# A transformer block with a gated delta rule: another order of the rounds, the decay scalars, the lanes and the output norm

## The edit

In the prefix stage the rounds of a block are cut into three lists: its lanes, the first 13 slots of its rounds (`body`) and the rest (`end`). The lanes are woven into the next block's key and value projections, together with the `end` of the block before; half of the adaLN and fold steps go there too. `body` is woven into the rest of that block's work. In the first full block the lanes run with the later part of the other projections. The decay scalars are cut into more steps (`scal3`), the lane step of size 8 into two, and the silus of the value convolution come before the logarithm of `sumsq`, in full blocks also before `scal0`. In full blocks the scaling of the output norm becomes a step of its own (`o_x`), which `norm_later` moves behind some later steps with matmuls.

```diff
--- before.py
+++ after.py
@@ -349,9 +349,12 @@
 
             seq = [("base", b)] + [(s, b, lvl) for lvl in range(4, 7) for s in ("merge_y", "merge_t")]
             seq += [("st_p", b), ("st_v", b), ("st_s", b)] + ([("st_o", b)] if full(b) else [])
-            out = [("gap",)] * 5 + [("lane", b, i) for i in range(4)] + [("lane_out", b), ("gap",), ("gap",), ("lane_T", b)]
+            out = [("gap",)] * 5 + [("lane", b, i) for i in range(5)] + [("lane_out", b), ("gap",), ("gap",), ("lane_T", b)]
             out += [("gap",)] * (6 if full(b) else 4)
+            lanes, out = out, []
             for slot in range(len(seq) + skew * 3):
+                if slot == 13 and not full(b):
+                    body, out = out, []
                 for c in range(NT):
                     i = slot - skew * c
                     if 0 <= i < len(seq):
@@ -359,18 +362,19 @@
                         out.append((s[0], s[1], c) + s[2:])
                     elif full(b):
                         out.append(("gap",))
-            return out
+            return (lanes, out + [("gap",)] * 8) if full(b) else (lanes, body, out)
 
         def prep_steps(b):
 
-            out = [("scal0", b)]
+            out = [] if full(b) else [("scal0", b)]
             for t in ((1, 0) if full(b) else (1,)):
                 for h in range(4):
                     out += [("conv_k", b, t, h)] + ([("ksq", b, t, h - 1)] if h else [])
                 out += [("ksq", b, t, 3)]
             k = [("k_tok", b, c) for c in range(NT)]
-            v_ = [("conv_v", b, c) for c in range(NT)]
-            out += [("scal1", b), v_[0], ("sumsq", b), v_[1], k[0], ("scal2", b), v_[2], k[1], v_[3], k[2], k[3]]
+            out += [("conv_v", b, c) for c in range(NT)] + ([("scal0", b)] if full(b) else [])
+            gap = [("gap",)] * 2 if full(b) else []
+            out += [("sumsq", b), k[0]] + gap + [("scal1", b), k[1]] + gap + [("scal2", b), k[2], ("scal3", b, 0), k[3], ("scal3", b, 1)] + gap
             dec = [("rows", b)]
             for c in range(NT):
                 dec += [("decay", b, c)]
@@ -412,15 +416,35 @@
             out += [("ffn_down", b, 0, G, tt) for G in range(3) for tt in range(NT)]
             for tt in range(NT):
                 out += [("ffn_down", b, 1, 0, tt)] + ([("final", b, tt - 1)] if tt else []) + [("ffn_down", b, 1, 1, tt)]
-                out += ([("final_x", b, tt - 1)] if tt else []) + [("ffn_down", b, 1, 2, tt)]
+                out += [("ffn_down", b, 1, 2, tt)] + ([("final_x", b, tt - 1)] if tt else [])
             return out + [("final", b, 3)]
+
+        def norm_later(steps):
+
+            out, owed, n = [], None, 0
+            for s in steps:
+                takes = 2 if s[0] == "merge_t" else 1 if s[0] in ("merge_y", "st_p", "st_v", "st_s", "st_o", "norm_T") else 0
+                if owed and (n + takes > 2 or s[0] in ("st_o", "o_T")):
+                    out.append(owed)
+                    owed = None
+                out.append(s)
+                if owed:
+                    n += takes
+                    if s[0] in ("ffn_g", "ffn_u", "ffn_down", "proj"):
+                        dense += 1
+                        if dense == 2:
+                            out.append(owed)
+                            owed = None
+                if s[0] == "st_o":
+                    owed, n, dense = ("o_x",) + s[1:], 0, 0
+            return out + ([owed] if owed else [])
 
         def order():
             yield ("setup",)
             yield from weave([("ada_load", 0), ("ada_load", 1)] + [s for j in range(4) for s in (("ada", j), ("ada_x", j), ("ada_load", j + 2))][:-1], norm_steps(0, 0)[0])
             yield ("mod_pp", 0)
             yield from norm_steps(0, 0)[1]
-            late = []
+            late, tail = [], []
             for b in range(NB):
                 nxt_n, nxt_T = norm_steps(b + 1, 0) if b + 1 < NB else ([], [])
                 prep, dec = prep_steps(b)
@@ -430,8 +454,14 @@
                     if NADA - 1 in ada_of[b]:
                         extra.insert(2 * len(ada_of[b]), ("mod_pp", 1))
                     rest = proj_rest(b) if b == LP else []
-                    A = weave(proj_kv(b) + rest + prep, extra, casts, nxt_n + [("gap",)]) + weave(nxt_T, dec)
-                    A = weave(A, late) if late else A
+                    if late:
+                        lanes, body, end = late
+                        n = len(extra) // 4 * 2
+                        A = weave(proj_kv(b), extra[:n], casts[:3], weave(lanes, tail), nxt_n[:2])
+                        tail = end
+                        A += weave(weave(rest + prep, extra[n:], casts[3:], nxt_n[2:] + [("gap",)]) + weave(nxt_T, dec), body)
+                    else:
+                        A = weave(proj_kv(b) + rest + prep, extra, casts, nxt_n + [("gap",)]) + weave(nxt_T, dec)
                     for j in ada_of[b]:
                         A.insert(A.index(("ada", j)) + 3, ("ada_x", j))
                     yield from A
@@ -439,9 +469,13 @@
                     continue
                 first = b == nblk_pre
                 if first:
-                    A = proj_kv(b) + weave(proj_rest(b), prep + dec)
-                    yield from weave(A, late)
-                    yield from weave(chunk_steps(b, 3), nxt_n + nxt_T + proj_kv(b + 1))
+                    lanes, body, end = late
+                    yield from weave(proj_kv(b), weave(lanes, tail))
+                    rest = proj_rest(b)
+                    yield from weave(weave(rest[:10], prep + dec), body + end)
+                    lanes, late = chunk_steps(b, 3)
+                    yield from weave(rest[10:], lanes)
+                    yield from norm_later(weave(late, nxt_n + nxt_T + proj_kv(b + 1)))
                     late = []
                     continue
                 p = b - 1
@@ -451,7 +485,7 @@
                 yield from op[:2] + [n2[0], op[2], n2[1], n2[4], op[3], n2[2], n2[5], n2[3], n2[6]]
                 rest = proj_rest(b)
                 yield from weave(rest[:2] + [n2[7]] + rest[2:-4] + n2T + rest[-4:], prep + dec)
-                yield from weave(ffn_steps(p), chunk_steps(b, 3), [("gap",)] * 2 + nxt_n + [("gap",)] + nxt_T + [("gap",)] * 4)
+                yield from norm_later(weave(ffn_steps(p), sum(chunk_steps(b, 3), []), [("gap",)] * 2 + nxt_n + [("gap",)] + nxt_T + [("gap",)] * 4))
                 late = [("final_x", p, 3)]
             p = NB - 1
             ld, op = out_steps(p)
@@ -1302,8 +1336,7 @@
 
             def scal2(b):
                 gc, gl, lk = sc[:, 192:208], sc[:, 208:224], sc[:, LK]
-                ex, V, R1 = sc[:, EXI], sc[:, CV], sc[:, CR]
-                n = 48 if full(b) else 32
+                ex, V = sc[:, EXI], sc[:, CV]
                 dve.wait_ge(*scd.at(b, "gl"))
                 dve.wait_ge(*sca.at(b, "lk"))
                 if b:
@@ -1320,6 +1353,10 @@
                     dve.tensor_copy(out=V[:, 32:48], in_=gc)
                 dve.wait_ge(*scd.at(b, "b"))
                 dve.tensor_tensor(out=ex[:, 32:48], in0=V[:, 16:32], in1=gl, op=ALU.add).then_inc(*scd.tick(b, "V"))
+
+            def scal3(b, piece):
+                V, R1 = sc[:, CV], sc[:, CR]
+                n = 48 if full(b) else 32
                 dve.wait_ge(*scd.at(b, "V"))
                 if b:
                     dve.wait_ge(*rows_mm.at(b - 1))
@@ -1330,11 +1367,13 @@
                 def as3(a):
                     return a[:, 0:n].rearrange("p (a b) -> p a b", a=n // 16)
 
-                dve.tensor_copy(out=part(0), in_=as3(V)).then_inc(*scd.tick(b, "h1"))
-                dve.wait_ge(*scd.at(b, "h1"))
-                dve.tensor_tensor(out=as3(R1), in0=as3(V), in1=part(0), op=ALU.subtract).then_inc(*scd.tick(b, "r1"))
-                dve.wait_ge(*scd.at(b, "r1"))
-                dve.tensor_copy(out=part(1), in_=as3(R1)).then_inc(*scd.tick(b, "h2"))
+                if piece == 0:
+                    dve.tensor_copy(out=part(0), in_=as3(V)).then_inc(*scd.tick(b, "h1"))
+                    dve.wait_ge(*scd.at(b, "h1"))
+                    dve.tensor_tensor(out=as3(R1), in0=as3(V), in1=part(0), op=ALU.subtract).then_inc(*scd.tick(b, "r1"))
+                    dve.wait_ge(*scd.at(b, "r1"))
+                    dve.tensor_copy(out=part(1), in_=as3(R1)).then_inc(*scd.tick(b, "h2"))
+                    return
                 dve.wait_ge(*scd.at(b, "h2"))
                 dve.tensor_tensor(out=as3(R1), in0=as3(R1), in1=part(1), op=ALU.subtract).then_inc(*scd.tick(b, "r2"))
                 dve.wait_ge(*scd.at(b, "r2"))
@@ -1401,9 +1440,10 @@
                     dve.tensor_tensor(out=at(lane_Z[:], 32, [68, 4], [16, 2], [1, 2]), in0=at(pr, 0, [4, 4], [2, 2], [1, 2]),
                                       in1=at(pr, 16, [4, 4], [2, 2], [1, 2]), op=ALU.add).then_inc(*lane_dve.tick(b, 2, 4))
                     dve.wait_ge(*lane_dve.at(b, 2, 4))
+                if i in (1, 2, 3):
+                    n = 4 if i == 1 else 8
```

(12 more changed lines are left out.)

## The computation

```python
def chunked_gated_delta_rule(q, k, v, g, beta):          # chunks of CHUNK tokens
    g = jnp.cumsum(blocks(g), axis=-1)
    decay = jnp.exp(jnp.where(causal, g[..., :, None] - g[..., None, :], -jnp.inf))
    k_beta = k * beta[..., None]
    lower = jnp.where(strict, jnp.einsum('bhncd,bhnsd->bhncs', k_beta, k) * decay, 0.0)
    tri = lower + jnp.eye(CHUNK, dtype=f32)
    rhs = jnp.concatenate([v * beta[..., None], k_beta * jnp.exp(g)[..., None]], axis=-1)
    sol = lax.linalg.triangular_solve(tri, rhs, left_side=True, lower=True, unit_diagonal=True)
    ...
    def step(state, inp):
        attn_c, u_c, w_c, q_c, k_c, gl_c = inp
        v_new = u_c - jnp.einsum('bhck,bhkv->bhcv', w_c, state)
        o_c = jnp.einsum('bhck,bhkv->bhcv', q_c, state) + jnp.einsum('bhcs,bhsv->bhcv', attn_c, v_new)
        state = state * jnp.exp(gl_c)[..., None, None] + jnp.einsum('bhck,bhcv->bhkv', k_c, v_new)
        return state, o_c
    ...

def reference(x, c, ...):
    mod = c_act @ w_ada[layer] + b_ada[layer]
    h = adaln(x, g_norm_mix[layer], shift_m, scale_m)
    p = h @ w_in[layer]
    gate_b, gate_c, h_conv, q, k, v, z, a, bt = jnp.split(p, split_at, axis=-1)
    ya = rms_norm(gate_b * causal_depthwise_conv(gate_c * h_conv, conv_w_mix[layer]) ...)
    q, k, v = jnp.split(jax.nn.silu(causal_depthwise_conv([q, k, v], conv_w_qkv[layer])), ...)
    q, k = l2_normalize(heads(q)), l2_normalize(heads(k))
    beta = jax.nn.sigmoid(bt)
    g_dec = -jnp.exp(a_log[layer]) * jax.nn.softplus(a + dt_bias[layer])
    o = chunked_gated_delta_rule(q, k, v, g_dec, beta)
    yb = rms_norm(o, g_dn_out[layer]) * jax.nn.silu(z)
    x = x + gate_m * (jnp.concatenate([ya, yb], axis=-1) @ w_out[layer])
    h = adaln(x, g_norm_ffn[layer], shift_f, scale_f)
    gt, up = jnp.split(h @ w_gate_up[layer], 2, axis=-1)
    x = x + gate_f * ((jax.nn.silu(gt) * up) @ w_down[layer])
    return adaln(x, g_norm_final, shift_o, scale_o)
```

## The kernel as it stood

| what | value |
|---|---|
| time, median of 3 runs | 2911.03 us (2831.21 to 2951.54) |
| the profiled execution | 2831.02 us, span of its slowest core 2829.6 us |
| PE busy | 2420.8 us (86%), x15809 |
| DVE busy | 1336.8 us (47%) |
| ACT busy | 928.2 us (33%) |
| POOL busy | 568.0 us (20%) |
| chain that ended last | PE 61%, DVE 11%, issue 8%, DMA 7%, ACT 5% |

### Its profile

The page is one execution under the profiler, slowest core; times in us unless marked ns, Lnnn a source line. Parts: engine busy times, 40 slices in busy tenths (PEclk is TensorE's granted clock), DMA queues, the critical chain, the costliest instruction groups (busy, mean ns, idle before and its releaser), DMA issues.

```text
span 2829.6 us, 49275 instructions; the slowest of 8 cores (2799.3 to 2829.6 us)
## 1 busy us (share of the span) xinstructions
PE 2420.8 (86%) x15809; PEld 1326.0 (47%) x16040; DVE 1336.8 (47%) x2659; ACT 928.2 (33%) x1513; POOL 568.0 (20%) x803
## 2 busy tenths in 40 slices
PE   4878777866695699998989989898998989999898
PEld 1444444444453454445545444454544444454443
DVE  2245665566555634534543453454345345434522
ACT  0423343344433252234225223422522441351221
POOL 3111442233302211211121021113102111210301
PEclk9778878877897899999999999999999999999999
DMA  7834457544531324363552536355253634524543
GB/s 188 194 105 110 128 146 188 128 125 106 157 113 43 105 77 150 112 186 95 171 167 85 152 106 192 103 162 164 83 151 118 202 102 156 169 80 136 159 132 127
DMA packets 361172, 380.30 MB, mean 134 GB/s; under 512 B 80944, under 2 KB 314672, under 8 KB 360928
## 3 DMA queue, kind: packets, MB, share of 16 engines
q1 hardware_dynamic: 350688, 355.78, 41.0%
q0 software_dynamic: 10240, 21.35, 5.3%
HBM read 364.35 MB, written 52.95 MB: 147 GB/s over the span
## 4 chain that ended last, share of the span: by engine, by line
PE 61%; DVE 11%; issue 8%; DMA 7%; ACT 5%; SPq 4%; POOL 3%; DVEq 1%; ACTq 0%; POOLq 0%; another core or an unknown queue 0%
PE ps L535 25%; PE ps L810 9%; PE ps L514 4%; DMA ring<-wout_bf 4%; PE ps L781 4%; PE ps L541 3%; PE ps L576 3%; SPq L930 2%; PE ps L524 1%; PE ps L667 1%; PE ps L685 1%; POOL st L981 1%; PE ps L587 1%; DMA arena<-lane_dr 1%; DVE arena L1467 1%
## 5 line engine op out<-in xcount | busy, mean ns | idle before, releaser
L535 PE MATMUL ps<-arena,ring 128*128 128x512 bf16 x2753 | 626.9, 379 | 16.9 <-ACT arena L1737 8.7
L535 PE MATMUL ps<-h1T,ring 128*128 128x512 bf16 (+1 forms) x1836 | 421.9, 383 | 19.8 <-DMA ring<-win_bf 8.5
L535 PEld LDWEIGHTS ps<-arena,ring 128*128 128x128 bf16 x2816 | 270.0, 98 | 321.0 <-issue 20.8
L810 PE MATMUL ps<-ring,arena 128*128 128x512 bf16 x1362 | 328.9, 392 | 2.7 <-issue 0.2
L535 PEld LDWEIGHTS ps<-h1T,ring 128*128 128x128 bf16 x1888 | 184.1, 102 | 224.3 <-issue 48.0
L1737 ACT ACTIVATE arena<-ps 128x512 f32<-128x512 f32 x176 | 104.3, 597 | 447.3 <-PE ps L535 444.4
L1539 DVE TENSOR_TENSOR arena<-ps,arena 128x512 bf16<-128x512 f32 x176 | 120.2, 689 | 259.5 <-PE ps L535 219.2
L810 PEld LDWEIGHTS ps<-ring,arena 128*128 128x128 bf16 x1408 | 137.2, 101 | 152.8 <-issue 19.3
L981 POOL TENSOR_TENSOR st<-st,prm 128x1 f32<-128x1 f32 (+2 forms) x192 | 157.5, 820 | 29.0 <-POOL st L1106 0.6
L1442 DVE TENSOR_TENSOR arena<-ps,cmb 128x512 bf16<-128x512 f32 x192 | 130.9, 684 | 51.3 <-PE ps L667 51.0
L1053 POOL TENSOR_SCALAR st<-st 128x1 f32<-128x1 f32 x96 | 22.6, 235 | 642.5 <-ACT xsb L1589 641.2
(11 more groups left out here) (207 smaller groups left out, 3730.1 us busy)
## 6 DMA issues: line engine op xcount, KB each, us to landing
ring<-wgu_bf SPq DMA_DIRECT2D x80, 1024.0 KB, 7.1
ring<-win_bf SPq DMA_DIRECT2D x59, 1024.0 KB, 7.3
ring<-wdn_bf SPq DMA_DIRECT2D x32, 1024.0 KB, 7.0
xin<-x_own SPq DMA_DIRECT2D x48, 512.0 KB, 5.2
ring<-w_ada SPq DMA_DIRECT2D x10, 2048.0 KB, 8.1
xin<-x_pre SPq DMA_DIRECT2D x32, 512.0 KB, 5.9
ring<-wout_bf SPq DMA_DIRECT2D x16, 1024.0 KB, 15.7
out<-arena SPq DMA_DIRECT2D x32, 512.0 KB, 3.1
```

The lines of the kernel that those rows point to most:

```text
L535: mm = pe.matmul(t[:, 0:n], lhsT=wt[:, kc, j * P:(j + 1) * P], rhs=hT[:, kc, c0:TB], start=(kc == 0), stop=(kc == 7))
L810: mm = pe.matmul(psk(("fd", b, hf, tt))[:], lhsT=actT[:, J, tt * P:(tt + 1) * P], rhs=rtile(("d", b, hf, G))[:, j, :], start=(J == 0), sto ...
```

## Expected

The prediction took TensorE to bound the kernel, with most to win in its idle first third. It summed 2831 - 65 - 15 - 15 = 2736 us, 8 in 10 between 2670 and 2835 us.

## Timing with the edit

New time over old: 0.990, so faster.

| what | before | after |
|---|---|---|
| time, ratio of after to before | | 0.990, 95% interval 0.987 to 0.993 |
| time, median of 6 runs each | 2868.95 us (2827.63 to 2951.54) | 2801.65 us (2795.53 to 3095.29) |
| the profiled execution, and its slowest core's span | 2831.02 us, 2829.6 us | 2808.88 us, 2807.5 us |
| PE busy | 2420.8 us | 2418.5 us |
| DVE busy | 1336.8 us | 1338.4 us |

The ratio is taken from undisturbed runs alone; the medians hold disturbed ones too. The change is worth 1%, some 28 us, where 95 us were forecast.

What follows compares the result with a forecast made beforehand.

Steps and rivals of the forecast that it cites:

- three quarters of the lane wait: First merge round's wait on the lane DMA, 40.3 us between 250 and 1000 us: 30 us of it saved.
- half of the other three waits: Between 250 and 1000 us, waits behind the masked product (23.4) and before the value solve (12.8, 11.1): 24 us saved.
- 65 us for the prefix and the first full block: About 54 us of waits saved between 250 and 1000 us, 65 us with the two blocks outside that window.
- Fewer gaps raise the clock: Fewer TensorE gaps raise its clock a little, worth perhaps 15 us on 550 us of busy time.
- The full blocks, 15 us: Later-scaled norm and shorter scalars save about 15 us over seven full blocks.
- a third of three listed waits: In full blocks, waits of 15.2, 14.9 and 8.4 us in 1250 us may lose a third over seven blocks.
- The other side: Tail operations delay prefix lanes; lane waits stay, 10 us added per block: about 2900 us; slower by over 2%: 0.08.

## Afterwards

### Why the prediction was wrong

**The outcome and its cause.** The kernel became 1% faster (ratio 0.990, 0.987 to 0.993), some 28 us, where 95 us and a time of 2736 us were forecast; 2801.65 us was measured. That lies inside the stated 2670 to 2835 us, but the gain is under a third of the forecast. In the profiled executions, as the mean of eight cores, the first full block became 13.0 us shorter (166.5 to 153.5 us), six later full blocks together 12.0 us (1471.3 to 1459.3 us), and the prefix from block 1 to block 8 only 9.4 us (633.7 to 624.3 us). Most of the gain forecast was to come from the prefix. It did not, for two reasons: TensorE's waits there, which were priced as time to be saved, did not shrink in sum, and two parts of the new prefix order work against each other. Carrying the last rounds of a block under the projections of a later block saves 11 to 14 us of prefix: with that part alone, in the old even order, the prefix took 608.5 us against 619.4 us without it. Gathering the lanes, half of the adaLN and fold steps, three casts and two loads of x into the projections costs 16 to 19 us: 624.3 against 608.5 us with the tail hidden, 638.7 against 619.4 us without. So the 9.4 us are 14.3 us from the finer steps and the silus, 10.9 us from the hidden tail and 15.8 us lost to the gathering.

**The step that failed: listed waits counted as savings.** The prediction took "three quarters of the lane wait and half of the other three waits" of TensorE between 250 and 1000 us, 30 and 24 us, and with the blocks outside that window 65 us for the prefix and the first full block. Of the 65 us, 22.4 us came (9.4 and 13.0). Without the gathering it would have been 38.5 us (prefix 608.5, first full block 153.2 us): the gathering explains 16 us of what is missing, and some 27 us stay missing without it. The waits did go from where they stood, and came back at other steps. On core 6, over the prefix, the waits behind VectorE's `merge_t` steps fell from 45.0 to 12.8 us; those behind the masked product of `merge_y` rose from 25.9 to 47.8 us, those behind `st_p` from 9.2 to 28.8 us, and those for `w_ada` and `w_ada_final` from 0 to 13.3 us. As the mean of eight cores all listed waits of TensorE together were 165.5 us before and 179.4 us after; with the tail hidden and nothing gathered they were 164.7 us, no less than before.

The largest of the lane waits was also put in the wrong stage: of the 40.3 us, 21.2 us were a single wait in the first full block. That one fell to 7.8 us, and with the old order of that block alone it was back at 20.3 us and the block at 165.5 us; the times of that kernel (0.992, 0.989 to 0.995) are too close to 0.990 to show it by themselves. In the prefix of core 6 the lane wait hardly moved; before, and after:

```profile
PE ps L667 <- DMA arena<-lane_dr: 27.0, 4, 9.4
```

```profile
PE ps L701 <- DMA arena<-lane_dr: 21.9, 3, 11.9
```

**Where the 10.9 us of the hidden tail come from.** Not from listed waits: without the gathering these were 163.9 us without the tail and 164.7 us with it. TensorE's busy time over the prefix fell instead, from 453.4 to 441.7 us for nearly the same matmuls. The gathering does act on the waits, which it raises by 12.0 us without the tail and by 14.7 us with it (means of eight cores).

**The finer steps and the silus helped, but were not sized.** With the old order of the prefix blocks and all else as changed, the prefix took 619.4 against 633.7 us and the kernel as a whole as long as the changed one (0.9897). Here too listed waits stayed (163.9 against 165.5 us) and TensorE's busy time fell (453.4 against 465.4 us). Which of the finer scalars, the finer lane steps and the silus gives this was not separated. What the silus ahead of the logarithms do stands in ScalarE's rows; before, and after, the table loads in front of the silus of key and value convolution over the whole kernel on core 6 (count, busy us, mean ns):

```profile
L1623 ACT ACT_TABLE_LOAD x32 | 41.1, 1283 | 6.5 <-PE ps L587 5.9
...
L1618 ACT ACT_TABLE_LOAD x8 | 10.3, 1283 | 9.7 <-PE ps L576 9.7
```

```profile
L1661 ACT ACT_TABLE_LOAD x10 | 12.8, 1283 | 12.4 <-PE ps L610 12.2
```

ScalarE has 76 instructions less over the kernel, all of them table loads (110 to 34), and is busy 94 us less (928.2 to 834.2 us). The time fell by far less than these 94 us; ScalarE is busy a third of the time.

**"Fewer gaps raise the clock", 15 us: no.** The gaps were no fewer, and the granted clock over the prefix was 0.81 before and after on core 6, and 0.83 both times as the mean of eight cores.

**The full blocks, 15 us: right in size.** Six of them gave 12.0 us; every kernel that kept this part of the change took 1456.6 to 1465.8 us there, against 1471.3 and 1474.6 us in the two without it. That a third of three listed waits would go is not how it came. On core 6 the waits behind the output norm's scaling (28.3 us behind `o_norm`), those of the value solve behind `st_p` (20.9 us) and those for the value convolution's silu (11.9 us) went; back came 17.9 us of the transposed rows waiting for the last scalar step, 17.1 us behind the scaling in its new place and 13.8 us of the state product behind `st_v`. As the mean of eight cores the listed waits of this stretch fell by 5.6 us (83.0 to 77.4 us), half of what the time shows, and the trace before lacks some matmul records there. No run undid this part alone.

**The other side.** The strongest way to a slower kernel was said to be the tail's steps standing between the lane steps on VectorE. The tail is the part that paid. What cost time was the other half, the gathering.

**What fell on the way.** GpSimd's queue seemed to be the reason: after the change VectorE waits 36 us in the prefix of core 6 for row scalars and for the scaled state that stand behind GpSimd's weight folds (the scaling of w_out and w_down). But light folds (8 of 1024 columns scaled, a step later; most folded weights left unscaled or stale) shortened the prefix by 29 us in the kernel before and by 32 us in the changed one, where only the changed one has more than 2.5 us of those waits; and with two of the four norms moved ahead of the folds VectorE's 19 us wait for row scalars went and the time did not change (0.9917). With light folds the old prefix order was again faster than the new one (0.9739 against 0.9797, prefix 580.3 against 592.4 us, with intervals apart), so the new prefix order costs time whatever GpSimd does. Spreading the adaLN products alone removed their weight waits and no time (0.9932).

**What stays open.** Which of the gathered steps costs the 16 to 19 us was not isolated; it is neither the adaLN products alone nor the first norms alone. With the gathering, TensorE's waits for the masked product over the prefix of core 6 are 49.3 us against 25.0 us without the hidden tail and 29.0 against 18.6 us with it, and for the lanes 34.0 against 21.6 us and 21.9 against 14.1 us. A reading that fits is that the rounds then fall into the stretch of small products, where VectorE sets the pace; that this is the cause is argued, not shown. Open too is why TensorE's busy time falls with the hidden tail.

### What to carry to other kernels

A wait listed for an engine is not a sum to be saved: where all engines follow one order, a wait removed at one step can come back at another. Nor does the sum of the listed waits give the gain: the hidden tail left it as it was (163.9 and 164.7 us) and shortened the stage by 10.9 us, through TensorE's busy time. Judge a move by the length of its stage in a kernel with that move alone. Look up in which stage a large wait lies before pricing it; here half of the largest row was one wait in one block, and that part did come. When a change bundles several moves, a gain and a loss can hide under a zero: the hidden tail without the gathering took 608.5 us of prefix against 624.3 with it, and 0.9859 against 0.990 of the time before.

### What the runs showed of the hardware

GpSimd's work makes VectorE slower even where VectorE hardly waits for it. With the folds made light in the kernel before, the same 779 VectorE instructions of the prefix took 353.74 instead of 380.06 us on core 6, though VectorE had waited only 2.5 us for the state that GpSimd scales. The scaling of x from SBUF to SBUF fell from 1357 to 834 ns in the mean, the masked product that reads PSUM stayed at 686 and 685 ns, and the kernel became 1.1% faster (0.9888). The Trainium skill, in "SBUF — State Buffer", section "SBUF: two separate sides", has VectorE and GpSimd share one pair of ports under an exclusive lock that is held for a whole instruction, for some forms of VectorE's operations; the rows agree, as the form from PSUM is untouched and the one between SBUF tiles is not. That the lock is what lengthens it, and not another effect of the lighter folds, no run here separates, nor how much of the 1.1% it is.
